# Scores and value products of two attention heads issued in turn in the halves of TensorE

## The chip, the cores and the metric

The kernel runs on the 8 cores of one Trainium2 chip. Every core runs the same program: core c computes the 128 frames of the output that begin at frame 128c, from a frame of 1,024 inputs that is padded with zeros ahead of the first one. Nothing is exchanged between cores. The metric is the device time of the slowest core, in microseconds (us).

## What is computed

One residual block over 1,024 frames of width 1,024. A normalised input goes through one projection; 8 heads of 64 do softmax attention over a band of chunks, 4 heads of 128 do a gated delta rule, both go through one output projection, and a SwiGLU layer follows. Cut to what the change touches:

```python
scores = jnp.einsum('bchqd,bckhd->bchqk', qc, kb) * (Dh ** -0.5)      # Dh = 64
scores = jnp.where(valid, scores + bias, -1e30)
p = jax.nn.softmax(scores, axis=-1)
out = jnp.einsum('bchqk,bckhd->bcqhd', p, vb)
...
v_new = u_n - w_n @ S                   # delta rule, one step a chunk
o = qd_n @ S + intra_n @ v_new
S = S * exp(gl_n) + kd_n.T @ v_new
```

All is float32. The first einsum is written out here with its indices in the order of its result.

## The kernel before

The program of a core has four stages: normalising and turning the input; 28 units of projection; the mixing loop; the output projection and the SwiGLU layer, whose weights come in units of 128 x 1,024 float32 (512 KB). Each weight unit is loaded by the SP queue into a ring of buffers, split by ScalarE (ACT, L421) and by VectorE or GpSimd (DVE, POOL, L425) into two parts that TensorE (PE) multiplies in its faster float32 format (L435).

The change lies in the mixing loop, nine rounds, i = 0 to 8. Each engine has a function for its share of a round (`mix_pe`, `mix_act`, `mix_dve`), executes it in the order in which it is written, and waits on semaphores for the others. Two kinds of work are woven together: the delta rule of 128 frames in each of the rounds 0 to 7 (with the preparation of the frames of the next round, called merge), and the attention of one head.

What TensorE does in a round, in order, with the line of the profile: scores of head i (`att_scores`, L1416; 64 rows of the array, 640 keys in pieces of 512 and 128); a merge product in the two diagonal quarters of the array (L1375, `merge_p`); the product of keys and state, which waits for VectorE's state of the round before (L1455); merge again (L1389, `merge_t`, behind VectorE's PP, L1005); five transposes of the probabilities of head i - 1 (`att_turn`, L1426, behind VectorE's scaling of SX, L1065); the products that give the new values (L1466, behind VectorE's DV, L1043); merge (L1396, L1379); five value products of head i - 2 (`att_pv`, L1437; all 128 rows, 64 columns of the array); the product for the state (L1477), which waits for ScalarE's copy VNEW (L750); merge (L1405, `merge_u`). In round 0 the scores stand behind L1375; in round 7 the delta rule's output (L1482, L1483) takes the place of the state's product; round 8 has the last transposes, value products of heads 6 and 7 and a sum (L1489).

VectorE in a round: PP (L1005), DV (L1043), merge (L1014), the scores plus bias into SX (L1050), PP (L1008), the state in four pieces with a merge step UT between the second and the third (L1059, L1021), reciprocal and scaling of the probabilities (L1063, L1065), a copy of head i - 2's output into Q (L1075, 64 rows) and, in even rounds from 4 on, the low part of a pair's mixed output (L1033). ScalarE: VNEW (L750), UT (L737), the turned probabilities PT (L759, one copy of 640 columns), the exponential (L762), and some splits of weights.

PSUM has eight banks of 512 float32 columns. The scores stand in bank 4 and a quarter of 5, the turned probabilities in bank 6 and a quarter of 7, the value products in the first quarter of bank 1. So one head's scores are there at a time.

The SP queue issues the loads of the last stage in a fixed order. Those into buffers that the mixing loop uses for other things wait in `unit_load` for the counts in `RAW_CLEAR`: two units for the last L1379 of the loop, three for scores and value products:

```python
RAW_CLEAR = ([((A["scores"], 4),), ((A["scores"], NHA),), ((A["scores"], NHA), (A["pv"], 2)), ((A["pv"], 6),)]
             + [((S["p_mm"], 2 * NT),)] * (RAW_LATE // 2) + [((S["new_mm"], NT),)] * (RAW_LATE // 2))
```

All further loads stand behind the one that waits for `pv` to reach 6.

Of the kernel before, what the change touches and what calls it, by code (L numbers as in the profile page):

```python
# [164 lines left out]
def hymba_block(nc, x, pad_mask, gate_cols, units, gain_mix, gain_q, gain_k, bias_rows, gain_att, conv_w, a_log, dt_bias,  # L165
                gain_dn, gain_ffn, gate_table, blocks, solved, solved_t, out):
    with ExitStack() as ctx:
# [6 lines left out]
        def overlapped(name, words, *layouts):  # L174

            got = []
            for layout in layouts:
# [91 lines left out]
             ("masked", "bias", "scores", "biased", "prob", "inv", "scaled", "turned", "pt", "pv", "ao", "sq", "sum", "ln",  # L269
# [110 lines left out]
        SCORE = 4 * HALF  # L380
        TURN = 6 * HALF
# [57 lines left out]
        with nc.Block() as block:  # L439
# [305 lines left out]
            def mix_act(act, i):  # L745
# [10 lines left out]
                if 1 <= i <= NHA:  # L756
                    act.wait_ge(A["turned"], i)
                    ge(act, A["pv"], i - 3)
                    act.activation(PT[:, (i - 1) % 3, :], ps_cols[:, TURN:TURN + KEYS], ACT.Copy).then_inc(A["pt"], 1)  # L759
# [276 lines left out]
            def mix_dve(dve, i):  # L1036
# [9 lines left out]
                if i < NHA:  # L1046
                    dve.wait_ge(A["scores"], i + 1)
                    dve.wait_ge(A["bias"], i + 1)
                    ge(dve, A["turned"], i - 3)
                    dve.tensor_tensor_reduce(SX[:, i % 4, :], ps_cols[:, SCORE:SCORE + KEYS], BIAS[:, i, :], -1.0, 3.0e38,  # L1050
                                             ALU.add, ALU.min, neg_max[:, i:i + 1]).then_inc(A["biased"], 1)
# [20 lines left out]
                for h in range(max(i - 2, 0), NHA if i == NHA else i - 1):  # L1072
                    rows = slice((h % 2) * DHA, (h % 2 + 1) * DHA)
                    dve.wait_ge(A["pv"], h + 1)
                    dve.tensor_copy(Q[rows, h // 2, :], ps_cols[rows, PV:PV + P]).then_inc(A["ao"], 1)  # L1075
# [333 lines left out]
            def att_scores(pe, i):  # L1409
                rows = slice((i % 2) * DHA, (i % 2 + 1) * DHA)  # L1410
                if i == 0:
                    pe.wait_ge(J["normed"], sums_to(NPROJ))
                    pe.wait_ge(evac_done, plain_to(NPROJ - 2))
                ge(pe, A["biased"], i)
                for first, last in ((0, HALF), (HALF, KEYS)):
                    mm = pe.matmul(ps_cols[:, SCORE + first:SCORE + last], Q[rows, i // 2, :], K[rows, i // 2, first:last],  # L1416
                                   start=True, stop=True)
                mm.then_inc(A["scores"], 1)

            def att_turn(pe, h):  # L1420
                pe.wait_ge(A["scaled"], h + 1)
                ge(pe, A["pt"], h)
                if h == 0:
                    pe.wait_ge(evac_done, plain_to(NPROJ - 1))
                for j in range(BAND):
                    mm = pe.transpose(ps_cols[:, TURN + j * P:TURN + (j + 1) * P], SX[:, h % 4, tokens(j)], ident[:, :])  # L1426
                mm.then_inc(A["turned"], 1)

            def att_pv(pe, h):
                rows = slice((h % 2) * DHA, (h % 2 + 1) * DHA)  # L1430
                pe.wait_ge(A["pt"], h + 1)
                ge(pe, A["ao"], h)
                if h == 0:
                    pe.wait_ge(J["free"], sides_to(NPROJ))
                for j in range(BAND):
                    first = j * P + (h % 2) * DHA
                    mm = pe.matmul(ps_cols[rows, PV:PV + P], V[:, h // 2, first:first + DHA], PT[:, h % 3, tokens(j)],  # L1437
                                   start=(j == 0), stop=(j == BAND - 1))
                mm.then_inc(A["pv"], 1)

            def mix_pe(pe, i):
                m = i + MERGED
                if 0 < i < NHA:
                    att_scores(pe, i)
# [45 lines left out]
                if i == NHA:  # L1490
                    att_pv(pe, NHA - 1)
# [174 lines left out]
```

## Time and profile before

| what | us |
| --- | --- |
| device time, median of 3 runs (lowest, highest) | 449.95 (448.65, 451.36) |
| profiled execution: span of the slowest core (7), first to last instruction | 448.1 |
| spans of the other cores | 438.3 to 443.4 |
| TensorE busy in the span (matmuls) | 405.6 |
| VectorE, ScalarE, GpSimd busy | 281.4, 255.4, 184.2 |
| mixing loop on core 7, first scores to output projection | 253.5 to 324.4 |

The record gives no time of its own for the profiled execution beyond its span; the three times are of other executions, and their median is 1.85 us above the span. Line numbers are those of the kernel before. In the profile a float32 matmul appears as two passes, so the ten passes of L1437 in a round are five matmuls. A chain of waits follows the work that ended last back to its beginning; a piece's start there is the end of the piece before it.

### The profile page before, as it was taken

To read this page: it belongs to the slowest core of one execution; us is meant where nothing else is said; L and a number is where in the kernel's file an instruction comes from. 1 tells how busy PE (TensorE), PEld (TensorE's weight loads), DVE (VectorE), ACT (ScalarE), POOL (GpSimd) and SP (SyncE) were. 2 spreads that over 40 slices of the span, in tenths; PEclk is the share of its full clock that TensorE was granted. 3 is DMA by queue.
4 is the path that set the end of the run, shared out by engine and by line. 5 is a ranking of instruction groups with operands and counts; after the bars stand their busy time and mean duration, and the time that the engine had idled before them with its cause. 6 is when DMAs were issued, how large, how long until landed. Compare 5 with 4: busy or idle time off the path is not lost.

```text
span 448.1 us, 6598 instructions; the slowest of 8 cores (438.3 to 448.1 us)
## 1 busy us (share of the span) xinstructions
PE 405.6 (91%) x2544; PEld 342.2 (76%) x2544; DVE 281.4 (63%) x395; ACT 255.4 (57%) x378; POOL 184.2 (41%) x121
## 2 busy tenths in 40 slices
PE   0699999979999798998899999999998899898986
PEld 0578678858887788997899888888776777686875
DVE  0772545454375545995321366656477999999993
ACT  2871766675657675363663323443674986596660
POOL 1260332355547622123321572202344475584860
PEclk9989999999999999999999999999998999999999
DMA  7940110262454225234933911001799999999941
GB/s 182 336 143 1 48 48 1 31 160 39 115 152 81 74 56 192 93 112 158 176 123 103 332 66 48 3 1 58 226 282 335 339 331 300 342 348 333 310 174 47
DMA packets 34814, 70.58 MB, mean 158 GB/s; under 512 B 16416, under 2 KB 16480, under 8 KB 34784
## 3 DMA queue, kind: packets, MB, share of 16 engines
q1 hardware_dynamic: 25456, 67.48, 48.2%
q10 hardware_dynamic: 9328, 2.68, 3.4%
q8 instruction: 20, 0.33, 0.3%
q14 instruction: 10, 0.08, 0.1%
HBM read 68.03 MB, written 2.13 MB: 157 GB/s over the span
## 4 chain that ended last, share of the span: by engine, by line
PE 44%; DVE 22%; DMA 17%; issue 6%; ACT 4%; POOL 3%; ACTq 2%; SPq 2%; DVEq 0%; POOLq 0%
PE ps L1289 16%; DVE SPLIT_X L425 11%; DMA BR<-gate_table 7%; PE ps L435 5%; DMA RAW_Y<-units 4%; DMA XIN<-x 3%; PE ps L1301 3%; DVE SPLIT_B L425 2%; PE ps L1437 2%; PE ps L1477 2%; PE ps L1416 2%; PE ps L1466 2%; PE ps L1227 2%; ACTq L467 2%; DMA RAW_B<-units 1%
## 5 line engine op out<-in xcount | busy, mean ns | idle before, releaser
L1289 PE MATMUL ps<-HT,SPLIT_B 128*128 128x512 f32 (+2 forms) x768 | 153.5, 357 | 3.3 <-DVE HT L903 2.4
L1289 PEld LDWEIGHTS ps<-HT,SPLIT_B 128*128 128x128 f32 x768 | 129.8, 190 | 18.9 <-DVE HT L903 2.6
L425 POOL TENSOR_TENSOR SPLIT_B<-RAW_B,SPLIT_B 128x1024 fp32r<-128x1024 f32 x18 | 43.2, 2402 | 108.2 <-ACT SPLIT_B L421 108.2
L435 PE MATMUL ps<-SPLIT_X,H2T 128*128 128x512 f32 (+1 forms) x204 | 45.4, 378 | 0.0
L435 PEld LDWEIGHTS ps<-SPLIT_X,H2T 128*128 128x128 f32 x204 | 36.5, 188 | 7.2 <-issue 0.3
L425 DVE TENSOR_TENSOR SPLIT_X<-RAW_Y,SPLIT_X 128x1024 fp32r<-128x1024 f32 x22 | 41.8, 1931 | 0.0
L425 POOL TENSOR_TENSOR SPLIT_X<-RAW_X,SPLIT_X 128x1024 fp32r<-128x1024 f32 x9 | 24.9, 2765 | 29.9 <-ACT SPLIT_X L421 29.9
L421 ACT ACTIVATE SPLIT_X<-RAW_Y 128x1024 fp32r<-128x1024 f32 x29 | 29.7, 1054 | 5.3 <-DMA RAW_Y<-units 4.9
L435 PE MATMUL ps<-SPLIT_X,HIDT 128*128 128x512 f32 x96 | 24.2, 398 | 2.3 <-DVE SPLIT_X L425 2.3
L421 ACT ACTIVATE SPLIT_B<-RAW_B 128x1024 fp32r<-128x1024 f32 x21 | 22.1, 1057 | 6.2 <-DMA RAW_B<-units 5.8
L750 ACT ACTIVATE VNEW<-ps 128x512 f32<-128x512 f32 x8 | 4.8, 597 | 35.9 <-PE ps L1466 35.9
L1301 PE MATMUL ps<-HO,RAW_B 128*128 128x128 f32 (+1 forms) x192 | 24.2, 278 | 0.0
L1219 PE MATMUL ps<-ident,XN 128*128 128x128 f32 x64 | 12.0, 350 | 13.4 <-DVE XN L897 13.3
L935 DVE SCALAR_TENSOR_TENSOR DV<-ps,taps,DV 128x1023 f32<-128x1023 f32 (+2 forms) x12 | 15.4, 1282 | 13.6 <-ACT DV L676 13.3
L425 POOL TENSOR_TENSOR SPLIT_X<-RAW_Y,SPLIT_X 128x1024 fp32r<-128x1024 f32 x7 | 19.9, 2844 | 8.3 <-ACT SPLIT_X L421 8.2
L935 DVE SCALAR_TENSOR_TENSOR DK<-ps,taps,DK 128x1023 f32<-128x1023 f32 (+2 forms) x12 | 15.4, 1282 | 12.2 <-ACT DK L676 11.9
L1301 PEld LDWEIGHTS ps<-HO,RAW_B 128*128 128x128 f32 x192 | 22.6, 191 | 0.2
L435 PEld LDWEIGHTS ps<-SPLIT_X,HIDT 128*128 128x128 f32 x96 | 17.4, 188 | 6.4 <-DVE SPLIT_X L425 3.1
L1219 PEld LDWEIGHTS ps<-ident,XN 128*128 128x128 f32 x64 | 10.3, 186 | 15.3 <-issue 12.5
L435 PE MATMUL ps<-SPLIT_B,H2T 128*128 128x512 f32 (+1 forms) x84 | 19.2, 382 | 1.9 <-DVE H2T L1082 1.9
L972 DVE SCALAR_TENSOR_TENSOR DD<-GR,gcum,causal 128x128 f32<-128x128 f32 x32 | 11.4, 417 | 15.0 <-DMA BR<-gate_table 15.0
L425 POOL TENSOR_TENSOR SPLIT_X<-RAW_B,SPLIT_X 128x1024 fp32r<-128x1024 f32 x4 | 11.9, 2985 | 20.6 <-ACT SPLIT_X L421 20.6
(222 smaller groups left out, 793.0 us busy)
## 6 DMA issues: line engine op xcount, KB each, us to landing
RAW_B<-units SPq DMA_DIRECT2D x43, 512.0 KB, 6.3
RAW_Y<-units SPq DMA_DIRECT2D x39, 512.0 KB, 14.4
RAW_X<-units SPq DMA_DIRECT2D x20, 512.0 KB, 14.9
XIN<-x SPq DMA_DIRECT2D x8, 512.0 KB, 13.5
BIAS<-bias_rows SPq DMA_DIRECT2D x8, 320.0 KB, 7.8
GR<-gate_table SPq DMA_DIRECT2D x8, 256.0 KB, 5.7
BR<-gate_table SPq DMA_DIRECT2D x8, 256.0 KB, 6.6
gain_mix_bc<-gain_mix ACTq DMA_DIRECT2D x1, 512.0 KB, 8.3
```

Source lines behind the costliest of these rows:

```text
L421: act.activation(split(j, 0), raw(j), ACT.Copy).then_inc(hi_act, 1)
L425: eng.tensor_tensor(split(j, 1), raw(j), split(j, 0).bitcast(F32), ALU.subtract).then_inc(lo_pool if lo_on_pool(j) else lo_dve, 1)
L435: mm = pe.matmul(o, left(part), right(other)[:, n * o.shape[-1]:(n + 1) * o.shape[-1]], start=(first and part == 0 and other == 0), stop=( ...
L467: sp.dma_start(tile[cols, :, :, cols].rearrange("r m h c -> r (m h) c"), at[b]).then_inc(done, 16)
L935: dve.scalar_tensor_tensor(out=part, in0=unit_ps(t, d), scalar=tap(t, d), in1=part, op0=ALU.mult, op1=ALU.add).then_inc(conv_tap if d < CO ...
L972: dve.scalar_tensor_tensor(out=DD[:, m % 2, h, :], in0=GR[:, m % 2, h, :], scalar=gcum[:, m, h:h + 1], in1=causal[:, :], op0=ALU.subtract, ...
L1219: mm = pe.transpose(ps[:, norm_bank(m) + k // 4, tokens(k % 4)], XN[:, m % 2, tokens(k)], ident[:, :])
L1227: mm = pe.matmul(ps[0:2 * NGATE, 2 + half, :].rearrange("p (m c) -> p m c", c=P), w, HT[:, 4 * half:4 * half + 4, other, k, :], start=(k = ...
L1289: mm = pe.matmul(ps[:, bank, col:col + (m1 - m0) * P].rearrange("p (m c) -> p m c", c=P), split(t, part)[:, tokens(k)], HT[:, m0:m1, other ...
L1301: mm = pe.matmul(ps[:, unit_bank(t), 0:HALO + P - first], raw(t)[:, tokens(k)], HO[:, k, first:HALO + P], start=(k == 0), stop=(k == KT - 1))
L1416: mm = pe.matmul(ps_cols[:, SCORE + first:SCORE + last], Q[rows, i // 2, :], K[rows, i // 2, first:last], start=True, stop=True)
L1437: mm = pe.matmul(ps_cols[rows, PV:PV + P], V[:, h // 2, first:first + DHA], PT[:, h % 3, tokens(j)], start=(j == 0), stop=(j == BAND - 1))
```

## The change

Two heads 2p and 2p + 1 are treated as a pair. Their scores are issued in one go, in rounds 0, 2, 4 and 6, as six matmuls that alternate between the upper and lower 64 rows of the array; their value products in one go, in rounds 3, 5, 7 and 8, as ten matmuls that alternate between the left and right 64 columns. Scores of both heads are now in PSUM at once: head 2p in bank 4 and a quarter of 5, head 2p + 1 in the rest of 5 and half of 6. The fourth matmul of a pair writes to bank 5 as the first one did, and waits for the first (`tail`). The turned probabilities move to bank 7 and, the last quarter of them, to bank 1 beside the value products; so ScalarE's copy is in two pieces, transposes wait for the copy of a pair's output (`ao`), and value products wait until the copy of the turned probabilities of one more head is done (`pt`). VectorE copies a pair's output at once. Where value products stood ahead of the state's product they now stand behind it.

```diff
-        SCORE = 4 * HALF
-        TURN = 6 * HALF
+        SCORES = (4 * HALF, 4 * HALF + KEYS)
+        TURNED = ((7 * HALF, 0, BAND - 1), (1 * HALF + P, BAND - 1, BAND))
...
-                    act.activation(PT[:, (i - 1) % 3, :], ps_cols[:, TURN:TURN + KEYS], ACT.Copy).then_inc(A["pt"], 1)
+                    for at, first, last in TURNED:
+                        pt = act.activation(PT[:, (i - 1) % 3, first * P:last * P], ps_cols[:, at:at + (last - first) * P], ACT.Copy)
+                    pt.then_inc(A["pt"], 1)
...
-                for h in range(max(i - 2, 0), NHA if i == NHA else i - 1):
-                    rows = slice((h % 2) * DHA, (h % 2 + 1) * DHA)
-                    dve.wait_ge(A["pv"], h + 1)
-                    dve.tensor_copy(Q[rows, h // 2, :], ps_cols[rows, PV:PV + P]).then_inc(A["ao"], 1)
+                if i >= 3 and (i % 2 or i == NHA):
+                    pair = NPAIR - 1 if i == NHA else (i - 3) // 2
+                    dve.wait_ge(A["pv"], 2 * pair + 2)
+                    dve.tensor_copy(Q[:, pair, :], ps_cols[:, PV:PV + P]).then_inc(A["ao"], 2)
...
-                ge(pe, A["biased"], i)
-                for first, last in ((0, HALF), (HALF, KEYS)):
-                    mm = pe.matmul(ps_cols[:, SCORE + first:SCORE + last], Q[rows, i // 2, :], K[rows, i // 2, first:last],
+                ge(pe, A["biased"], 2 * pair)
+
+                for n, (half, first, last) in enumerate(((0, HALF, KEYS), (1, 3 * P, KEYS), (0, 0, 2 * P), (1, 0, 3 * P // 2),
+                                                         (0, 2 * P, HALF), (1, 3 * P // 2, 3 * P))):
+                    rows, at = HALVES[half], SCORES[half]
+                    if n == 3:
+                        pe.wait_ge(A["tail"], pair + 1)
+                    mm = pe.matmul(ps_cols[:, at + first:at + last], Q[rows, pair, :], K[rows, pair, first:last],
                                    start=True, stop=True)
...
+                ge(pe, A["ao"], 2 * ((h - 1) // 2))
...
+                pe.wait_ge(A["pt"], min(2 * pair + 3, NHA))
+                ge(pe, A["ao"], 2 * pair)
                 for j in range(BAND):
...
+                    for half, rows in enumerate(HALVES):
+                        first = j * P + half * DHA
+                        mm = pe.matmul(ps_cols[rows, PV:PV + P], V[:, pair, first:first + DHA],
+                                       PT[:, (2 * pair + half) % 3, tokens(j)], start=(j == 0), stop=(j == BAND - 1))
+                        if j == BAND - 1:
+                            mm.then_inc(A["pv"], 1)
...
-                if 0 < i < NHA:
-                    att_scores(pe, i)
+                if 0 < i < NHA and i % 2 == 0:
+                    att_scores(pe, i // 2)
...
-                if i >= 2:
-                    att_pv(pe, i - 2)
                 if i < NT:
                     pe.wait_ge(S["new"], i + 1)
...
+                if i >= 3 and i % 2:
+                    att_pv(pe, (i - 3) // 2)
```

TensorE before, from the merge product of round 4 to the key product of round 5 (PT and V: value products; K and Q: scores):

```order
L1379 MATMUL ps<-TT,NL 64x64 x4
L1437 MATMUL ps<-PT,V 64x128 x5
L1477 MATMUL ps<-VNEW,DK 128x128 x4
L1405 MATMUL ps<-UT,PP 64x64 x4
L1416 MATMUL ps<-K,Q 128x512
L1416 MATMUL ps<-K,Q 128x128
L1375 MATMUL ps<-TT,NL 64x32 x8
L1455 MATMUL ps<-STATE,KN 128x128 x4
```

TensorE with the change, the same place: round 4 ends without value products and round 5 begins without scores:

```order
L1381 MATMUL ps<-TT,NL 64x64 x4
L1488 MATMUL ps<-VNEW,DK 128x128 x4
L1407 MATMUL ps<-UT,PP 64x64 x4
L1377 MATMUL ps<-TT,NL 64x32 x8
L1468 MATMUL ps<-STATE,KN 128x128 x4
```

Between the state's product and the key product that needs the state, three batches are gone and only the two merge products stand there.

TensorE with the change, from the merge product of round 5 to the key product of round 6:

```order
L1381 MATMUL ps<-TT,NL 64x64 x4
L1488 MATMUL ps<-VNEW,DK 128x128 x4
L1449 MATMUL ps<-PT,V 64x128 x10
L1407 MATMUL ps<-UT,PP 64x64 x4
L1423 MATMUL ps<-K,Q 128x128
L1423 MATMUL ps<-K,Q 128x256 x2
L1423 MATMUL ps<-K,Q 128x192
L1423 MATMUL ps<-K,Q 128x256
L1423 MATMUL ps<-K,Q 128x192
L1377 MATMUL ps<-TT,NL 64x32 x8
L1468 MATMUL ps<-STATE,KN 128x128 x4
```

Here a pair's value products and the next pair's scores both stand between the state's product and the key product; the value products have moved behind L1488.

## Rows read from the trace of the kernel before

**Rows 1.** The page's head.
```profile
span 448.1 us, 6598 instructions; the slowest of 8 cores (438.3 to 448.1 us)
```
**Rows 2.** Chain of waits, mixing loop's ends (start us, us, what, instructions).
```profile
253.52 1.27 PE ps L1416 x4
255.38 1.09 PE ps L1466 x8
...
315.97 1.16 PE ps L1466 x8
324.42 5.68 PE ps L435 x24
```
**Rows 3.** Chain of waits from round 4 to round 5.
```profile
289.62 0.89 PE ps L1466 x8
...
291.56 1.24 PE ps L1437 x10
292.80 1.09 PE ps L1477 x8
293.88 0.60 PE ps L1405 x8
294.49 1.27 PE ps L1416 x4
295.76 0.58 PE ps L1375 x16
296.35 1.09 PE ps L1455 x8
297.44 0.58 PE ps L1389 x16
298.02 0.70 PE ps L1426 x5
```
**Rows 4.** Timeline of TensorE at L1375, 10 ns from 295.69 (start, us, instructions).
```profile
295.69 0.25 PE L1375 MATMUL ps<-TT,NL 64*64 64x32 f32 x2
```
**Rows 5.** Timeline of TensorE at L1405, 10 ns from 293.81.
```profile
293.81 0.27 PE L1405 MATMUL ps<-UT,PP 64*64 64x64 f32 x1
```
**Rows 6.** Weight loads of L1437, mixing loop (xcount | busy us, mean ns | idle before).
```profile
L1437 PEld LDWEIGHTS ps<-PT,V 128*64 128x64 f32 x80 | 8.5, 136 | 1.4 <-issue 0.9
```
**Rows 7.** Timeline of VectorE, rounds 4 and 5 (and the scaling of round 3).
```profile
286.31 1.20 DVE L1065 TENSOR_SCALAR SX<-SX,row_inv 128x640 f32<-128x640 f32 x1
...
294.87 0.59 DVE L1059 SCALAR_TENSOR_TENSOR STATE<-STATE,EXL,ps 128x128 f32<-128x128 f32 x2
...
295.57 0.55 DVE L1065 TENSOR_SCALAR SX<-SX,row_inv 128x640 f32<-128x640 f32 x1
...
296.23 0.33 DVE L1033 SCALAR_TENSOR_TENSOR MIXS<-Q,gain_att_col,MIXS 128x128 fp32r<-128x128 f32 x1
296.49 0.34 DVE L1005 TENSOR_SCALAR PP<-ps,row_mask 128x128 f32<-128x128 f32 x1
```
**Rows 8.** Timeline of ScalarE, round 5.
```profile
299.65 0.60 ACT L750 ACTIVATE VNEW<-ps 128x512 f32<-128x512 f32 x1 [6.61 <-PE ps L1466]
...
300.62 0.71 ACT L759 ACTIVATE PT<-ps 128x640 f32<-128x640 f32 x1
```
**Rows 9.** Chain of waits at the mixing loop's end, rounds 7 and 8.
```profile
318.37 0.42 PE ps L1482 x2
...
320.35 0.55 PE ps L1426 x5
...
322.13 1.06 PE ps L1489 x2
```
**Rows 10.** The SP queue, loads of units at the loop's end (timeline).
```profile
314.13 4.59 SPq L405 DMA_DIRECT2D RAW_X<-units  x3
```
**Rows 11.** The SP queue's waits, 285 to 335 us (us in total, times, longest).
```profile
SPq L405 <- PE ps L1437: 3.4, 1, 3.4
```
**Rows 12.** SwiGLU stage: busy of PE, PEld, DVE, ACT, POOL, then clock, DMA share, GB/s.
```profile
395.00:415.00 20.00, 18.70 (x84) 14.91 (x83) 20.00 (x11) 14.73 (x16) 13.74 (x6) 1.00 1.01 340
```

More of the change, by code:

```diff
@@ L268, in hymba_block @@
         A = {n: sem("att_" + n) for n in
-             ("masked", "bias", "scores", "biased", "prob", "inv", "scaled", "turned", "pt", "pv", "ao", "sq", "sum", "ln",
+             ("masked", "bias", "tail", "scores", "biased", "prob", "inv", "scaled", "turned", "pt", "pv", "ao", "sq", "sum", "ln",
               "rs", "hi", "lo")}
@@ L1049, in mix_dve @@
                     ge(dve, A["turned"], i - 3)
-                    dve.tensor_tensor_reduce(SX[:, i % 4, :], ps_cols[:, SCORE:SCORE + KEYS], BIAS[:, i, :], -1.0, 3.0e38,
+                    dve.tensor_tensor_reduce(SX[:, i % 4, :], ps_cols[:, SCORES[i % 2]:SCORES[i % 2] + KEYS], BIAS[:, i, :], -1.0, 3.0e38,
                                              ALU.add, ALU.min, neg_max[:, i:i + 1]).then_inc(A["biased"], 1)
@@ L1407, in merge_u, with att_scores @@
                 mm.then_inc(S["u_mm"], 1)
-            def att_scores(pe, i):
-                rows = slice((i % 2) * DHA, (i % 2 + 1) * DHA)
-                if i == 0:
+            def att_scores(pe, pair):
+                if pair == 0:
                     pe.wait_ge(J["normed"], sums_to(NPROJ))
-                    pe.wait_ge(evac_done, plain_to(NPROJ - 2))
-                ge(pe, A["biased"], i)
-                for first, last in ((0, HALF), (HALF, KEYS)):
-                    mm = pe.matmul(ps_cols[:, SCORE + first:SCORE + last], Q[rows, i // 2, :], K[rows, i // 2, first:last],
+                    pe.wait_ge(evac_done, plain_to(NPROJ - 1))
+                ge(pe, A["biased"], 2 * pair)
[5 more added lines that the diff above has]
+                    mm = pe.matmul(ps_cols[:, at + first:at + last], Q[rows, pair, :], K[rows, pair, first:last],
                                    start=True, stop=True)
-                mm.then_inc(A["scores"], 1)
+                    if n == 0:
+                        mm.then_inc(A["tail"], 1)
+                mm.then_inc(A["scores"], 2)
             def att_turn(pe, h):
@@ L1422, in att_turn, with att_pv @@
                 ge(pe, A["pt"], h)
[L1423 to L1432, printed above, removed]
+                ge(pe, A["ao"], 2 * ((h - 1) // 2))
                 if h == 0:
                     pe.wait_ge(J["free"], sides_to(NPROJ))
-                for j in range(BAND):
[L1436 to L1439, printed above, removed]
+                for at, first, last in TURNED:
+                    for j in range(first, last):
+                        mm = pe.transpose(ps_cols[:, at + (j - first) * P:at + (j - first + 1) * P], SX[:, h % 4, tokens(j)],
+                                          ident[:, :])
+                mm.then_inc(A["turned"], 1)
+            def att_pv(pe, pair):
+                pe.wait_ge(A["pt"], min(2 * pair + 3, NHA))
+                ge(pe, A["ao"], 2 * pair)
+                for j in range(BAND):
+                    for half, rows in enumerate(HALVES):
[4 more added lines that the diff above has]
+                            mm.then_inc(A["pv"], 1)
             def mix_pe(pe, i):
                 m = i + MERGED
-                if 0 < i < NHA:
-                    att_scores(pe, i)
+                if 0 < i < NHA and i % 2 == 0:
+                    att_scores(pe, i // 2)
                 if m < NT:
@@ L1490, in mix_pe @@
                 if i == NHA:
-                    att_pv(pe, NHA - 1)
+                    att_pv(pe, NPAIR - 1)
             def h2_turn(pe, half):
```

## The prediction

> **What bounds the kernel now.** I read the chain of waits first. From the first scores at 253.52 us to the output projection at 324.42 us [rows 2] it runs through TensorE almost alone: a full round, from one batch of new values (289.62) to the next (298.72, where the transposes that begin at 298.02 end), takes 9.10 us, and its pieces are TensorE's batches end to end with no wait between them [rows 3]. So in this loop, 70.90 us long, a batch that gets shorter shortens the round, until another engine is late. A round holds one batch of scores, 1.27 us, and one of value products, 1.24 us [rows 3]; each uses half of the array. The last stage is another matter: from 395 to 415 us VectorE is busy all the time and the DMA share is 1.01 at 340 GB/s [rows 12]. It can only start sooner, not run faster, and its loads start when the loop lets go of buffers [rows 10, 11].
>
> **Do two halves run at once?** The trace before has one batch that alternates between halves, the diagonal quarters of L1375. In the first 10 ns of it two matmul passes have started [rows 4]; at L1405, in one quarter, one has [rows 5]. Sixteen passes take 0.58 us at L1375, eight take 0.60 us at L1405 [rows 3], though a pass of L1375 streams 32 columns and one of L1405 64. So alternating quarters do run side by side, passes of the second starting before the first matmul's second pass. For the scores (halves of the rows, all columns) and for the value products (halves of the columns, all rows) no row shows it; the bounds are full overlap and none.
>
> **The change, part by part.**
> - *Scores of a pair.* With no overlap 2 x 1.27 = 2.54 us; with full overlap 1.27, since each half streams one head's 640 columns. I take 1.50: the fourth matmul waits for the first (`tail`) through TensorE's pipeline and a semaphore, at most some 0.25 us (a pass takes 0.27 from its start to its end [rows 5]). I lean to overlap because the rows of the two heads are as separate as at L1375.
> - *Value products of a pair.* None: 2 x 1.24 = 2.48 us; full: 1.24. I take 1.30. Weight loads of L1437 already run under the passes before them: 80 loads of 136 ns leave 1.4 us idle [rows 6]. The Trainium skill, "TensorE: Matmul & The Clock Gate", Part 3 (The mechanism), says that a weight load overlaps with running matmuls only where its group of rows differs, and that matmuls start and end in strict order; the two column halves share all their rows. By it these products would gain nothing, which is the second rival. Rows 6 and rows 4 speak against its strict reading. The same part gives 2.38 for three column tiles and 3.07 for four row tiles; an estimate from that page would be 1.57 and 1.65 us here, and a total of some 447.3 us.
> - *Rounds that lose their scores* (odd ones). Up to the end of the state's product a round without value products takes 291.56 - 289.62 + 1.09 = 3.03 us from its new values [rows 3]. Before, merge, scores and merge filled 0.60 + 1.27 + 0.58 us until the key product; now that product waits for VectorE's state, which ends at 295.46, 1.58 us after the state's product (293.88) [rows 3, 7]. So 1.27 us less work brings the key product only 2.47 - 1.63 = 0.84 us forward. Behind it VectorE is late: state 1.58, reciprocal and scaling to 296.12 (0.66), low part 0.33 in rounds from 4 on, PP 0.34 [rows 7], then merge 0.58 and transposes 0.70 [rows 3]. The scaling is 0.55 us or 1.20 us [rows 7]; I take 1.20 for round 2, where a split of weights runs on GpSimd as before, 0.55 else.
>   Steps from new values to new values: round 0 to 1: 3.03 + 1.63 + 1.09 + 0.58 + 0.70 = 7.0. Round 2 to 3: 3.03 + 1.58 + 0.66 + 0.65 + 0.34 + 0.05 + 1.28 = 7.6. Round 4 to 5: 3.03 + 1.58 + 0.66 + 0.33 + 0.34 + 0.05 + 1.28 = 7.3. Round 6 to 7 has no merge any more: 3.03 + 1.63 + 1.09 and DV 0.75 (315.97 less the end of the key product) = 6.5; I take 6.6. The 0.05 is a semaphore.
> - *Rounds that get both batches.* TensorE bound: 3.03 + 1.30 + 0.60 + 1.50 + 0.58 + 1.09 + 0.58 + 0.70 = 9.4 (rounds 3 to 4 and 5 to 6); without value products 8.1 (round 1 to 2). The state runs under 3.4 us of batches there.
> - *The added wait on `pt`.* The value products need one more copy by ScalarE, which starts behind VNEW and UT: 299.65 + 0.60, UT, then PT from 300.62 [rows 8]. In two pieces I put PT at 0.85 (0.71 plus the fixed part of a second instruction, bounded by 0.71 twice): ready 2.8 us after the new values began, and the value products now stand 3.03 us after. Nothing in rounds 3 and 5. Behind the waiting products would be queued merge and the next scores.
> - *Rounds 7 and 8.* Before: 8.45 us from the new values (315.97) to 324.42 [rows 2]. Now the value products no longer fill ScalarE's time: new values 1.16, then VNEW 0.60 and PT 0.85 with semaphores, 1.5 in all; products 1.30; output 1.98 (318.37 to 320.35) [rows 9]; ScalarE's squaring, taken as VNEW, 0.75 with semaphores, over the transposes (0.55) [rows 9]; sum 1.06 [rows 9]; products 1.30. Together 9.1.
> - *The added wait on `ao`* before transposes: the copy of a pair follows the scaling by 0.3 us, which is over when the transposes come in rounds 4 and 6, and in round 8 it lies under the output's 1.98. Nothing. The late scores of round 0 wait for the last projection copied out: nothing seen to be late.
> - *Start:* 255.38 - 253.52 = 1.86 [rows 2], plus 0.23 for the longer first batch: 2.1.
>
> **The sum.** 2.1 + 7.0 + 8.1 + 7.6 + 9.4 + 7.3 + 9.4 + 6.6 + 9.1 = 66.6 us against 70.90: 4.3 us less. Gross, four pairs save 4 x (1.04 + 1.18) = 8.9; about half is given back to VectorE's state and to rounds 7 and 8.
>
> **Does it reach the end?** The output projection follows the loop at once [rows 2]. In the SP queue the load that waits for the sixth head's value products was held 3.4 us [rows 11] to about 318.4. Pair 2's products now end 1.98 + 0.75 + 1.06 + 1.30 = 5.1 us before the loop's end of 320.1, at 315.0: 3.4 us sooner. The two units issued ahead of it from 314.13 [rows 10] (512 KB each, 1.5 us at 340 GB/s [rows 12]) need only scores that now come a round earlier and the merge of round 6, so they are through by then: up to 2.4 us more. Loads lead by 3.4 to 5.8, the loop by 4.3. I pass on 4.3.
>
> The profiled execution's span is 448.1 [rows 1], so 443.8; the median of the runs shown stands 1.85 above that span, and I put the gain against it: 449.95 - 4.3 = **445.6 us**. A measurement of this kernel tells 0.5% (2.25 us) from no change.
>
> **Rivals.**
> - *A, the forecast*, both overlap: 445.6, own range 443.5 to 447.7 (scores 1.27 to 1.6, products 1.24 to 1.4, the scaling 0.65 slower or faster in three rounds, 1.3 us between runs). Chance 0.60.
> - *B, one kind does not overlap.* Value products: 1.18 more at four places (rounds 3, 5, 7, 8), 4.7: 450.3, chance 0.15, the page's rule above. Scores: 1.04 at four places, 4.2: 449.8, chance 0.07. For: no row shows such halves. Against: L1375.
> - *C, neither overlaps: slower.* TensorE then takes both batches one after the other in rounds 3 to 6 while VectorE's state makes it wait in rounds 2, 4 and 6: 4.3 less 8.9, so 454.5. 
> - *D, the last stage gives it back:* the loop is shorter, but loads or VectorE, both full [rows 12], start no sooner than half of it: 448. For: one late load holds all others. Against: that load moves too. Chance 0.11.
>
> **Range and chances.** 443.4 to 451.0 holds nearly all of A, most of B and D; C and the edges are left out, under 2 in 10. Faster by over 0.5% (under 447.7): 0.54 of A and 0.04 of D, 0.58. Within: 0.33 (B, the rest of D and A). Slower: 0.09 (C, and the upper edge of B).
>
> **What would show it.** Scores: twelve passes of a pair in 1.3 to 1.6 us, two starting within 10 ns. Value products: twenty passes in 1.25 to 1.4. Key products of odd rounds preceded by a wait for VectorE's STATE or PP. Steps alternating near 7.3 and 9.4. New values of round 7 followed by about 1.5 us in which TensorE waits for PT. The load behind `pv` 6 about 3.4 us sooner. I am wrong if a pair takes twice a head's time, if steps of even rounds stay near 9, or if the loop is 4 us shorter and the end is not.

## The result and the profile after

The changed kernel takes 453.94 us (median of 4 executions, 449.36 to 454.71), the kernel before 449.30 us beside it: a ratio of 1.0123 with an interval of 1.0069 to 1.0176. It is slower, by more than the 0.5% that a measurement tells from no change; 445.6 us was forecast. Ratios here compare only those executions that the record counts as fast for their own kernel, so slow ones of either kernel are left out. The profiled execution was the quickest of the four, 449.36 us. Its page's head:

```profile
span 447.6 us, 6632 instructions; the slowest of 8 cores (434.4 to 447.6 us)
```

The chain of waits of this core, core 5, from the state's product of round 2 to the scores of round 4, and the two batches of a pair two rounds later (start us, us, what). Value products are now L1449, scores L1423, the merge on the diagonal quarters L1391, VectorE's scaling L1067:

```profile
270.56 1.10 PE ps L1488 x8
...
273.33 0.04 DVE SX L1067
273.37 2.37 issue
275.74 0.35 DVE PP L1007
276.09 0.04 issue
276.13 1.06 PE ps L1391 x16
277.19 1.26 PE ps L1437 x5
278.45 1.71 PE ps L1479 x8
...
282.05 2.00 PE ps L1488 x8
284.06 2.15 PE ps L1449 x20
286.21 0.60 PE ps L1407 x8
286.81 1.39 PE ps L1423 x8
...
301.36 1.24 PE ps L1449 x20
302.60 0.60 PE ps L1407 x8
303.21 1.39 PE ps L1423 x8
```

Two things stand here. From 301.36 on a pair's twenty value passes take 1.24 us and its scores 1.39 us; one head alone took 1.24 and 1.27 before [rows 3]. So the halves do run at once. But in round 3 the chain leaves TensorE for VectorE's scaling, and afterwards every batch takes nearly twice its time: new values 1.71 us instead of 0.89, a pair's value products 2.15 instead of 1.24. The windows of core 5 say why (busy us of PE, PEld, DVE, ACT, POOL, then granted clock, DMA share, GB/s):

```profile
271.70:275.70 4.00, 2.30 (x32) 1.93 (x32) 3.96 (x7) 1.35 (x3) 2.34 (x1) 0.99 0.01 4
275.70:285.90 10.20, 9.77 (x67) 9.04 (x69) 3.41 (x10) 3.60 (x7) 1.77 (x1) 0.50 0.00 1
285.90:289.90 4.00, 4.00 (x54) 3.35 (x50) 2.11 (x7) 0.40 (x1) 0.58 (x1) 1.00 0.01 4
```

For 10.2 us TensorE is granted half its clock, 1.2 GHz. Such a stretch is called a fall below. Six of the eight cores show one at this place, for 3.4, 6.8 or 10.2 us; in the kernel before no core shows one in the loop. Core 7 has none, so its rows show the change without the clock. Its TensorE there (timeline; in brackets the idle time before, and what ended it):

```profile
269.40 0.66 PE L1377 MATMUL ps<-TT,NL 64*64 64x32 f32 x16 [0.51 <-DVE UT L1023]
269.98 1.16 PE L1468 MATMUL ps<-STATE,KN 128*128 128x128 f32 x8
272.77 0.66 PE L1391 MATMUL ps<-PP,UT 64*64 64x32 f32 x16 [1.63 <-DVE PP L1007]
```

TensorE stands still for 0.51 us and, 1.7 us of work later, for 1.63 us. (The 2.37 us of the chain are VectorE's scaling; the first part of it lies beside the key product. The expectations below give this wait as "about 2.4 us"; on TensorE it is 1.63.) PP waits behind the scaling on VectorE, whose timeline in core 7 stands here with GpSimd's split of a weight tile:

```profile
269.76 2.34 POOL L425 TENSOR_TENSOR SPLIT_B<-RAW_B,SPLIT_B 128x1024 fp32r<-128x1024 f32 x1 [8.79 <-ACT SPLIT_B L421]
269.96 2.49 DVE L1067 TENSOR_SCALAR SX<-SX,row_inv 128x640 f32<-128x640 f32 x1
```

and the same pair before the change, in round 2:

```profile
275.72 2.35 POOL L425 TENSOR_TENSOR SPLIT_B<-RAW_B,SPLIT_B 128x1024 fp32r<-128x1024 f32 x1 [8.81 <-ACT SPLIT_B L421]
277.23 1.20 DVE L1065 TENSOR_SCALAR SX<-SX,row_inv 128x640 f32<-128x640 f32 x1
```

Read the ends. Before, the split ends at 278.07 and the scaling at 278.43; after, at 272.10 and 272.45. In both the scaling ends 0.35 to 0.36 us behind the split, whenever it began. It makes next to no way while the split runs, so its time is what is left of the split plus 0.36: 0.84 + 0.36 = 1.20, and 2.14 + 0.35 = 2.49. The Trainium skill, "SBUF — State Buffer", section "Who interferes with whom", has VectorE and GpSimd share a pair of ports that one instruction holds to its end while the other waits, with a scaling of this form among those that can take it; the two pairs of rows agree.

Steps from new values to new values on core 7, with the forecast in brackets: 7.26 (7.0), 7.97 (8.1), **8.86 (7.6)**, 9.21 (9.4), 7.19 (7.3), 9.21 (9.4), 6.75 (6.6), and 8.83 (9.1) to the output projection; the start 1.97 (2.1). The loop, from the first scores to the first L435, takes 67.25 us there; with a fall of the clock it takes 68.87 to 72.71. On core 5 round 3 to 4 takes 12.75 us.

Step 0 to 1 takes 7.26 us on core 7 and on three others. On the remaining four it takes 7.78 to 8.20 us, since the scaling of round 0 meets another instruction of GpSimd, an addition for the bias. In core 2:

```profile
248.58 1.54 POOL L600 TENSOR_TENSOR BIAS<-BIAS,PADB 128x640 f32<-128x640 f32 x1
248.73 1.73 DVE L1067 TENSOR_SCALAR SX<-SX,row_inv 128x640 f32<-128x640 f32 x1
250.78 0.66 PE L1391 MATMUL ps<-PP,UT 64*64 64x32 f32 x16 [0.87 <-DVE PP L1007]
```

The scaling ends 0.34 us behind the addition; on core 7 it takes 0.55 us. Before, the same scaling took up to 1.73 us (core 4), but the step was 7.96 us on six of eight cores, at scalings from 0.55 to 1.44 us: TensorE still had work in that time.

The last stage, from the first L435 to the end, takes 124.6 to 124.7 us on all eight cores; before, 120.2 to 122.2 on five and 123.7 on three. Two things lengthen it. VectorE's two low parts at the loop's end, core 7 after:

```profile
314.53 2.41 POOL L425 TENSOR_TENSOR SPLIT_X<-RAW_X,SPLIT_X 128x1024 fp32r<-128x1024 f32 x1 [1.58 <-ACT SPLIT_X L421]
315.57 1.52 DVE L1035 SCALAR_TENSOR_TENSOR MIXS<-Q,gain_att_col,MIXS 128x128 fp32r<-128x128 f32 x1
317.12 2.83 POOL L425 TENSOR_TENSOR SPLIT_X<-RAW_X,SPLIT_X 128x1024 fp32r<-128x1024 f32 x1 [0.17 <-ACT SPLIT_X L421]
317.62 2.48 DVE L1035 SCALAR_TENSOR_TENSOR MIXS<-Q,gain_att_col,MIXS 128x128 fp32r<-128x128 f32 x1
```

and before:

```profile
322.81 2.37 POOL L425 TENSOR_TENSOR SPLIT_X<-RAW_X,SPLIT_X 128x1024 fp32r<-128x1024 f32 x1 [0.26 <-ACT SPLIT_X L421]
324.78 0.54 DVE L1033 SCALAR_TENSOR_TENSOR MIXS<-Q,gain_att_col,MIXS 128x128 fp32r<-128x128 f32 x1
325.85 0.34 DVE L1033 SCALAR_TENSOR_TENSOR MIXS<-Q,gain_att_col,MIXS 128x128 fp32r<-128x128 f32 x1
```

The same collision: 1.52 and 2.48 us instead of 0.54 and 0.34. Each low part that began beside a split ends 0.14 or 0.15 us behind it. And some 17 us later TensorE waits for H2T (its timeline in core 7, and the windows around it):

```profile
332.04 4.61 PE L435 MATMUL ps<-SPLIT_B,H2T 128*128 128x512 f32 x12 [1.87 <-DVE H2T L1084]
```

```profile
331.10:332.80 1.70, 0.76 (x3) 0.67 (x4) 1.67 (x4) 1.13 (x2) 1.44 (x1) 1.00 0.93 328
332.80:336.20 3.40, 3.40 (x9) 2.65 (x9) 2.60 (x3) 0.00 (x0) 0.95 (x1) 0.50 1.03 359
336.20:345.00 8.80, 8.80 (x41) 7.07 (x41) 7.12 (x7) 7.78 (x11) 1.66 (x1) 1.00 1.01 346
```

Again half the clock behind a wait, on all eight cores; before, on the three that take 123.7 us. A wait alone does not settle it, though. In round 7 the change adds two more (core 7):

```profile
304.38 1.16 PE L1468 MATMUL ps<-STATE,KN 128*128 128x128 f32 x8 [1.02 <-DVE STATE L1061]
308.87 1.31 PE L1449 MATMUL ps<-PT,V 128*64 128x128 f32 x20 [1.39 <-ACT VNEW L750]
```

All eight cores have these two, and on none the clock falls behind them.

### The profile page after: what moved, and what is told of

Read it like the earlier page. It is cut to its first block, busy times and chain, and to the rows that moved or that the text cites. A ratio compares the mean times of both kernels' runs of the same rounds, so it can differ in the third digit from the quotient of the medians.

```text
span 447.6 us, 6632 instructions; the slowest of 8 cores (434.4 to 447.6 us)
## 1 busy us (share of the span) xinstructions
PE 403.6 (90%) x2560; PEld 342.3 (76%) x2560; DVE 286.1 (64%) x391; ACT 255.5 (57%) x386; POOL 185.7 (41%) x121
## 4 chain that ended last, share of the span: by engine, by line
PE 50%; DVE 23%; DMA 7%; issue 7%; ACT 6%; POOL 3%; ACTq 2%; SPq 0%; DVEq 0%; POOLq 0%
PE ps L1291 21%; DVE SPLIT_X L425 12%; PE ps L435 5%; DMA BR<-gate_table 4%; PE ps L1303 3%; DMA XIN<-x 3%; PE ps L1488 2%; PE ps L1479 2%; DVE SPLIT_B L425 2%; PE ps L1229 2%; DVE DV L937 2%; ACTq L467 2%; PE ps L1468 1%; PE ps L1221 1%; PE ps L1449 1%
## 5 line engine op out<-in xcount | busy, mean ns | idle before, releaser
L435 PE MATMUL ps<-SPLIT_X,H2T 128*128 128x512 f32 (+1 forms) x204 | 45.4, 378 | 0.0
L425 DVE TENSOR_TENSOR SPLIT_X<-RAW_Y,SPLIT_X 128x1024 fp32r<-128x1024 f32 x22 | 44.0, 2032 | 0.0
L435 PEld LDWEIGHTS ps<-SPLIT_X,H2T 128*128 128x128 f32 x204 | 36.5, 188 | 7.2 <-issue 0.3
L435 PE MATMUL ps<-SPLIT_X,HIDT 128*128 128x512 f32 x96 | 24.8, 401 | 4.5 <-DVE SPLIT_X L425 4.5
L1221 PE MATMUL ps<-ident,XN 128*128 128x128 f32 x64 | 12.9, 368 | 13.7 <-DVE XN L899 13.7
L435 PEld LDWEIGHTS ps<-SPLIT_X,HIDT 128*128 128x128 f32 x96 | 17.3, 188 | 9.4 <-DVE SPLIT_X L425 6.2
L435 PE MATMUL ps<-SPLIT_B,H2T 128*128 128x512 f32 (+1 forms) x84 | 19.2, 383 | 1.9 <-DVE H2T L1084 1.9
L974 DVE SCALAR_TENSOR_TENSOR DD<-GR,gcum,causal 128x128 f32<-128x128 f32 x32 | 14.0, 498 | 8.4 <-DMA BR<-gate_table 8.4
```

Of the source, the lines that this page charges most:

```text
L425: eng.tensor_tensor(split(j, 1), raw(j), split(j, 0).bitcast(F32), ALU.subtract).then_inc(lo_pool if lo_on_pool(j) else lo_dve, 1)
L435: mm = pe.matmul(o, left(part), right(other)[:, n * o.shape[-1]:(n + 1) * o.shape[-1]], start=(first and part == 0 and other == 0), stop=( ...
L974: dve.scalar_tensor_tensor(out=DD[:, m % 2, h, :], in0=GR[:, m % 2, h, :], scalar=gcum[:, m, h:h + 1], in1=causal[:, :], op0=ALU.subtract, ...
L1221: mm = pe.transpose(ps[:, norm_bank(m) + k // 4, tokens(k % 4)], XN[:, m % 2, tokens(k)], ident[:, :])
```

## The experiments

**Theory 1:** the scaling of round 2 falls on GpSimd's split; TensorE, whose odd rounds now have no scores to fill the wait, stands still, and its clock falls. **Theory 2, the rival:** two heads at once by themselves draw the clock down. **Theory 3:** the last stage takes the rest back, by the collision at the loop's end and by the clock. In the table the loop is the mean of 8 cores, "wait" is TensorE's wait for PP where the scaling meets the first split, "late fall" the one near 17 us into the last stage; the last stage is given without and with it, on cores that show no other fall. "none" says that no such core is there. ScalarE makes five splits of the output projection's weights, and GpSimd works on each right behind it; a schedule lists the rounds of the five, (2, 3, 5, OWN, NT) in both kernels, where OWN is 7 and NT, 8, is the loop's end.

| kernel | wait, us | cores with a fall in the loop | loop, us | last stage, us | cores with late fall | ratio to before |
|---|---|---|---|---|---|---|
| before | 0 | 0 | 70.95 | 120.2 to 122.2; 123.7 | 3 | 1 |
| the change | 1.63 | 6 | 69.89 | none; 124.6 to 124.7 | 8 | 1.0123 [1.0069, 1.0176] |
| change_again | 1.62 | 6 | 69.67 | 123.0; 124.6 | 4 | 1.0153 [1.0090, 1.0216] |
| values_paired | 0.87 | 0 | 67.05 | 122.9; 124.5 | 4 | 0.9858 [0.9792, 0.9925] |
| scores_paired | 0.59 | 2 | 73.21 | 122.1; 123.7 | 3 | 1.0048 [0.9974, 1.0121] |
| split_round1 | 0.81 | 1 | 66.90 | 121.2 to 123.2; 124.6 to 124.7 | 3 | 0.9942 [0.9894, 0.9991] |
| filled_wait | filled | 1 | 68.30 | 121.2 to 123.1; 124.6 to 124.9 | 3 | 0.9970 [0.9915, 1.0024] |
| split_round7 | 1.62 | 7 | 69.94 | 122.1; 123.7 | 2 | no interval |
| values_moved | 0 | 0 | 66.79 | 120.5; 123.7 | 4 | 0.9973 [0.9909, 1.0037] |
| values_filled | 0 | 0 | 66.89 | 120.4 to 122.2; none | 0 | 0.9900 [0.9818, 0.9982] |
| change_cleared | 0 | 0 | 65.95 | 120.9 to 122.2; none | 0 | 0.9795 [0.9752, 0.9837] |
| values_cleared | 0 | 0 | 66.20 | 121.2 to 122.9; none | 0 | 0.9854 [0.9790, 0.9917] |
| before_filled | 0 | 0 | 70.90 | 120.2 to 122.2; none | 0 | 0.9983 [0.9908, 1.0059] |

In several executions two or four cores also show a granted clock of 0.81 through most of the last stage (values_moved: cores 0 to 3); those cores are left out of the column of the last stage. split_round7 was timed in three executions only (447.39 to 452.99 us).

**One half of the change alone: values_paired.** Value products in pairs, scores one head at a time. The edit, cut to the place of the call:

```diff
...
-                if i >= 2:
-                    att_pv(pe, i - 2)
+                if i >= 3 and i % 2:
+                    att_pv(pe, (i - 3) // 2)
...
```

> The kernel before with the value products alone paired; scores stay one head a round, turned probabilities stay in banks 6 and 7. Theory 1 (TensorE starves behind VectorE's scaling in rounds without scores, and the granted clock then falls to 1.2 GHz): scores cover the state in every round, so no step is over 9.3 us, no core shows a fall of the clock in the loop, the loop takes 66 to 67.5 us on all cores (70.9 before) and the total is 2.5 to 4.5 us under the kernel before. Theory 2 (two heads at once in the array bring the clock down by themselves): falls in the loop on most cores, loop 69 us or more. Theory 3 (the loop is no matter, the last stage takes back what it gets): loop as in theory 1, but 124.6 us from its end to the end of the span instead of 120 to 124, and no gain in the total.

1.4% faster, with no fall in the loop on any core. The scaling still meets the split (2.43 us), but a batch of scores stands in round 3 and covers part of it; TensorE waits 0.87 us (its timeline, core 3):

```profile
266.20 0.66 PE L1389 MATMUL ps<-PP,UT 64*64 64x32 f32 x16 [0.87 <-DVE PP L1005]
```

So two heads' value products at once do not draw the clock down. The last stage, 122.9 us without and 124.5 with the late fall, is lengthened as in the change.

**The other half: scores_paired.** The change with value products one head at a time, in every round, the edit cut in the same way:

```diff
...
-                if i >= 3 and i % 2:
-                    att_pv(pe, (i - 3) // 2)
+                if i >= 2:
+                    att_pv(pe, i - 2)
...
```

> The changed kernel with value products of one head a round again; scores stay paired. Theory 1: rounds 1, 3, 5 and 7 have no scores, so TensorE waits for VectorE as in the changed kernel, 8 to 10 us for the step from round 2 to 3, the clock falls in the loop on most cores, and the loop takes 70 us or more, no better than before. Theory 2: fewer falls than with both paired, since the pairs' value products are gone. Theory 3: the last stage is as long as in the changed kernel, 124 to 125 us.

No gain that can be measured. The loop is longer than before: on core 0, 72.6 us, of which 10.74 (before 8.38) lie between the new values of round 7 and the output projection; of the steps only 4 to 5 (8.61 against 9.09) and 6 to 7 (7.99 against 8.17) are clearly shorter. Two cores show a fall in the loop, one of them behind the waits of round 3, 0.51 and 0.59 us, and not most cores as theory 1 expected: its premise, a long wait for PP, did not come about. The last stage missed theory 3 too, with 122.1 and 123.7 us instead of 124 to 125. The two low parts meet no split here (0.35 us each), and TensorE begins with H2T 16.0 us into the last stage instead of 16.9 in the change.

**The collision moved: split_round1.** The change with the first split one round earlier, where a pair's scores stand ahead of the wait:

```diff
-                if i in (2, 3, 5, OWN, NT):
-                    hi_part(act, W_OUT + (2, 3, 5, OWN, NT).index(i))
+                for n, at in enumerate((1, 3, 5, OWN, NT)):
+                    if at == i:
+                        hi_part(act, W_OUT + n)
```

> The changed kernel with one move: ScalarE's split of the first unit of the output projection, and with it GpSimd's half of that split, in round 1 instead of round 2. Theory 1: the scaling of round 2 takes 0.55 us instead of 2.49 us, the step from round 2 to 3 is 7.0 to 7.3 us instead of 8.85 to 9.78 us, no core shows a fall of the clock in the loop, loop 65 to 66 us. Theory 2: the clock falls in the loop as before, steps of 10 to 12 us from round 3 to 4. Theory 3: loop as in theory 1, total gains less than 1 us on the changed kernel because the last stage gets longer.

The split now meets the scaling of round 1, which takes 2.49 us: step 1 to 2 is 8.86 us, step 2 to 3 7.16, and the loop 66.9 us where 65 to 66 was expected. The move itself saves 0.8 us (the two steps sum to 16.02 instead of 16.83), but behind the wait, now 0.81 us, no core's clock falls any more, and 1.2% slower becomes 0.6% faster. The one fall left stands on core 7 behind the wait of 1.02 us in round 7. Where one split stands decides the sign of this change.

**The wait filled: filled_wait.** The collision stays; five matmuls of identity by HO, whose result nothing reads, stand in TensorE's wait:

```diff
+                if i == 3:
+                    for _ in range(5):
+                        pe.matmul(ps_cols[:, 6 * HALF + 2 * P:7 * HALF], ident[:, :], HO[:, :, :].rearrange("p k c -> p (k c)")[:, 0:2 * P], start=True, stop=True)
```

> The changed kernel with five added float32 matmuls of 256 columns (about 2.1 us) on TensorE in round 3, between the product of keys and state and the merge product that waits for VectorE; their results are not used. Theory 1: VectorE is as late as in the changed kernel (step from round 2 to 3 of 8.85 us, at most 9.2 us) but TensorE does not idle, so the clock stays at 2.4 GHz in the loop on all or nearly all cores and the step from round 3 to 4 is 9.2 us everywhere; loop 67 to 68 us. Theory 2: the clock falls all the same. Theory 3: no change of the total beyond 1 us.

This parts the wait from the clock. Core 4's TensorE there:

```profile
266.54 1.16 PE L1468 MATMUL ps<-STATE,KN 128*128 128x128 f32 x8
267.54 2.32 PE L1472 MATMUL ps<-HO,ident 128*128 128x256 f32 x10
269.79 0.66 PE L1391 MATMUL ps<-PP,UT 64*64 64x32 f32 x16
```

The step grows by 0.46 us, to 9.32, for work that is of no use; yet no core shows a fall there, step 3 to 4 is 9.21 on all eight, and the kernel is no longer slower than before. The one fall left stands in round 0 to 1, behind waits of 0.51 and 0.61 us. So the clock was a cost of its own. In the mean core's loop the falls of rounds 2 to 4 cost 2.3 us in the change and 1.6 in change_again (steps 2 to 3 and 3 to 4 together, less the 18.07 us that they take without a fall), and 1.5 to 4.5 on a core that has one; the collision costs 1.7 in step 2 to 3 on every core (8.86 against 7.16).

**The change again: change_again**, unedited.

> The change once more, unedited, for a second interval and a second look at the cores. Theory 1 (VectorE's scaling in round 2 takes 2.49 us beside GpSimd's split, TensorE waits about 2.4 us, and on most cores its granted clock is then 0.5 for 3.4 to 10.2 us): the fall stands at the same place, step 2 to 3 at 8.8 to 8.9 us, on about 6 of 8 cores and not always on the same ones; the loop is 67.3 to 67.9 us on cores without a fall and 69 to 73 with one; last stage 124.6 us on all or nearly all; ratio about 1.01. A fault of one execution only: falls on 0 to 2 cores, ratio about 1.00.

The same place, again 6 of 8 cores, not the same ones (2 and 5 have none); 1.5% slower. Four cores show no late fall and take 123.0 us, four show it and take 124.6: so the late fall costs 1.6 us, and 0.9 us over the 122.1 of the kernel before is left that has nothing to do with the clock.

**The collision at the loop's end: split_round7.** The change with schedule (2, 3, 5, OWN, OWN), the fifth split in round 7.

> The change with the fifth split of weights taken in round 7 beside the fourth, so that none runs on GpSimd at the loop's end. Collision theory of the last stage: VectorE's mixed_lo there takes again about 0.5 and 0.35 us instead of 1.52 and 2.48, and the last stage is 122.1 us on a core whose granted clock doesn't fall in it and 123.7 on one where it does (change: 123.0 and 124.6). Rival, the last stage is longer since loads come in another order: 123.0 and 124.6 still. The loop is as in the change: 67.3 to 67.9 us without a fall, and a fall behind round 2 on most cores.

The low parts on VectorE are short again (core 4):

```profile
320.87 0.34 DVE L1036 SCALAR_TENSOR_TENSOR MIXS<-Q,gain_att_col,MIXS 128x128 fp32r<-128x128 f32 x1
321.73 0.35 DVE L1036 SCALAR_TENSOR_TENSOR MIXS<-Q,gain_att_col,MIXS 128x128 fp32r<-128x128 f32 x1
```

and the last stage is 122.1 and 123.7 us: the 0.9 us was this collision. The loop is that of the change; six cores show the fall behind round 2, and a seventh shows one in step 0 to 1.

**Values alone, splits moved: values_moved.** values_paired with schedule (3, 3, 5, OWN, OWN).

> Only the value products in pairs, and the first split of weights taken from round 2 to round 3. If the scaling beside the split is what makes step 2 to 3 long (8.80 us with the values alone in pairs), that step comes to about 7.9 and the loop from 67.1 to about 66.2 us, with no fall of the clock in it; last stage unchanged at 122.1 to 124.5. About 0.7 us more than the values alone give, so a ratio of 0.983 to 0.986 against before. If not, the loop stays at 67.1 and the ratio at 0.986; if round 3 is now the late one, step 3 to 4 grows from 9.10 by up to 1.9 and nothing is won.

Half a miss. Step 2 to 3 is 7.86 as expected, but the end of the loop grows from 7.45 to 8.21 us, so the loop is 66.8 and not 66.2. ScalarE now makes two splits there, and TensorE's sum waits 0.98 us for ScalarE's squares ORS (core 0):

```profile
309.82 2.00 ACT L421 ACTIVATE SPLIT_X<-RAW_X 128x1024 fp32r<-128x1024 f32 x2
312.65 1.13 PE L1491 MATMUL ps<-ORS,ones 128*128 128x512 f32 x2 [0.98 <-ACT ORS L755]
```

The ratio is worse than without the move, in a run where four of the profiled execution's cores show the clock of 0.81; what the move alone is worth in time stays open.

**The late wait filled: values_filled.** values_moved and six filler matmuls, at two places:

```diff
+            def filler(pe, times):
+                for _ in range(times):
+                    pe.matmul(ps_cols[:, 0:2 * P], ident[:, :], HO[:, :, :].rearrange("p k c -> p (k c)")[:, 0:2 * P],
+                              start=True, stop=True)
...
+                                filler(pe, 2)
                                 h2_turn(pe, 0)
...
+                filler(pe, 4)
```

> As the run with the values in pairs and the split in round 3, with six more matmuls of identity by HO (256 columns, into a bank that nothing reads then): two ahead of the first transposes of H2, four ahead of the feed-forward part. They add work and no result. If TensorE's wait for H2T in the last stage is what the fall of the clock at about 17 us behind the first output projection follows, that fall is gone from the cores that have it, and the last stage is 122.1 us on all 8 instead of 123.7 on half of them: the mean of the cores 0.6 to 0.8 us shorter. If the fall has another cause, it stays on 3 to 8 cores and the time doesn't change.

TensorE's wait for H2T falls from 1.88 to 0.16 us (core 0, behind the filler L1497), and the late fall is gone:

```profile
322.29 1.89 PE L1497 MATMUL ps<-HO,ident 128*128 128x256 f32 x8
324.35 3.02 PE L435 MATMUL ps<-SPLIT_B,H2T 128*128 128x512 f32 x12 [0.16 <-DVE H2T L1083]
```

The same twelve passes took 4.61 us above, under the fall. In all four kernels with this filler no core of 32 shows the late fall; without it 3 to 8 cores of 8 do, save in split_round7 with 2.

**All three causes out of the way: change_cleared.** The whole change, schedule (3, 3, 5, OWN, OWN), and the six filler matmuls.

> The whole change, with the three things that theories 1 and 3 name taken out of its way: the first split of weights in round 3, the fifth in round 7, and six filler matmuls in the last stage's waits. If these three are all that failed, what is left is the forecast: step 2 to 3 about 7.2 us instead of 8.86, step 3 to 4 at 9.2 on every core, no fall of the clock in the loop, loop 65.5 us (forecast 66.6), last stage 120.4 to 122.2 us where no other fall comes; 5.4 us less in the loop than before, so a ratio of 0.983 to 0.989. If two heads at once draw the clock down by themselves, falls stay in the loop on several cores, and the ratio stays near 1.01. If the split in round 3 makes another engine late, step 3 to 4 grows past 9.5.

2% faster than before, the lowest ratio of all: 442.7 us against 452.2 on the same chip (medians of the executions compared). No fall in the loop on any core; step 2 to 3 is 7.16 us, 3 to 4 is 9.21; the loop is 65.55 us on its shortest core and 65.95 in the mean, the last stage back at 122.1. Its TensorE in round 3 (core 0) has lost the wait for PP and keeps the one of 0.51 us:

```profile
271.48 0.65 PE L1378 MATMUL ps<-TT,NL 64*64 64x32 f32 x16 [0.51 <-DVE UT L1024]
272.07 1.16 PE L1469 MATMUL ps<-STATE,KN 128*128 128x128 f32 x8
273.16 0.66 PE L1392 MATMUL ps<-PP,UT 64*64 64x32 f32 x16
```

Theory 2 falls here: the same pairs of heads, and the full clock throughout the loop. The waits of 1.02 and 1.39 us in round 7 are there too. They stand on all 56 cores of the seven kernels with paired scores, and the clock falls behind the first of them on one.

**Its controls.** values_cleared is values_paired with schedule (3, 3, 5, OWN, NT) and the filler:

> Only the value products in pairs, the first split in round 3, the fifth where it was (behind the loop), and the six filler matmuls. Loop 66.0 us: steps 7.86 and 9.10 as with the split moved, and 7.45 from round 7 on as with the values alone in pairs (8.21 with the fifth split in round 7). Last stage 120.4 to 122.2 us. Ratio 0.984 to 0.990; if the scores in pairs are worth nothing once the values are, the same time as the whole change cleared, if they are worth what the loops say, 0.5 us more.

The loop is as expected, 65.96 us at best. The last stage is not: 122.9 us on most cores, where 120.4 to 122.2 was expected, though none shows the late fall. The fifth split still stands at the loop's end, and the low parts take 1.4 and 2.5 us. The intervals of its ratio, 0.9854, and of change_cleared's, 0.9795, overlap, so what paired scores add to the time is not settled. In the mean loop it is 0.25 us: on cores where nothing else is late they save 0.70 us in steps 0 to 1 and 2 to 3 and 0.67 in 4 to 5, but the end of the loop takes 8.83 instead of 7.45 us. values_filled has change_cleared's schedule and filler, and differs from it only in the scores and what they bring with them: there they are worth 0.94 us of the loop, and the intervals overlap again. before_filled is the kernel before with the filler:

> The kernel before with the six filler matmuls alone, as a control: what of the last two gains comes from the filler and not from the pairs. Loop unchanged at 70.9 us; the fall at about 17 us behind the first output projection, on 3 of 8 cores in the kernel before, gone; so 0 to 0.7 us shorter, ratio 0.998 to 1.001.

No difference that can be told: the gain of change_cleared is not the filler's.

## Why the prediction was wrong

- *Overlap: right.* 1.24 us (taken 1.30) for values and 1.39 (taken 1.50) for scores; rivals B and C, no overlap of one kind or of both, fell. The rule weighed there, the Trainium skill's "TensorE: Matmul & The Clock Gate", Part 3 (The mechanism), that a weight load overlaps with running matmuls only where its group of rows differs, would by the prediction's strict reading have given 2.48; the trace shows 1.24.
- *Steps: right but one on core 7.* Seven terms and the start missed core 7 by at most 0.3 us. On other cores a second one missed, and core 7 was luck: step 0 to 1, forecast as 7.0 us with a scaling of 0.55, takes 7.6 us in the mean of the change's cores and 8.0 in change_again, by the collision with GpSimd's addition. The two waits of rounds 7 and 8, and "nothing" for the added wait on `ao`, held too.
- *The step that failed: "The scaling is 0.55 us or 1.20 us; I take 1.20 for round 2".* A duration was carried over that was no duration of the instruction, but what remained of another engine's. The change brings the scaling forward to 0.2 us behind the split's start, and it takes 2.49 us. That is 1.3 us in step 2 to 3, 8.86 us for 7.6; with the split elsewhere (change_cleared) the step is 7.16.
- *What was left out: the clock.* The prediction's own steps put new waits into TensorE's stream (VectorE's state is late in rounds 2, 4 and 6) and priced each at its length. All its batch times were rows at a granted clock of 1.00. Behind waits of 0.51 and 1.63 us the clock fell on 12 of 16 cores (18 of 24 with split_round7), for 3.4 to 10.2 us; behind 0.51 and about 0.6 (scores_paired) on 1 of 8 at that place, behind 0.51 alone (change_cleared, steps 2 to 3 and 4 to 5) on none, and behind 1.02 and 1.39 on 1 of 56. Three more falls stand in step 0 to 1 of other runs, behind 0.51 and 0.54 to 1.02. Why it falls on some cores and not on others stays open. Core 5 lost 4.45 us by it (loop 71.70 against 67.25).
- *"I pass on 4.3" to the end: wrong for this kernel, not for its reason.* Rival D had loads or VectorE hold the start. The load behind the sixth head's value products left the queue 2.6 us sooner after the first scores on core 7 (forecast 3.4), the loop ended 3.65 sooner, and with causes removed the last stage is as long as before (change_cleared 122.1) behind a loop 5.0 us shorter in the mean. What took time back was the collision, 0.9 us, and the late fall, 1.6 us on five cores more than before.

The sum over the profiled executions: loop 69.89 against 70.95, last stage 124.63 against 122.37, so 1.2 us more in the mean core where 4.3 less was forecast. Of the 3.3 us by which the mean loop exceeds the forecast's 66.6, 2.3 are the falls of rounds 2 to 4, 1.3 the scaling of round 2 and 0.6 step 0 to 1; the other steps and the start came out 0.9 shorter than forecast.

The time is that of the slowest core, and there is more in it than this. The cores' mean span over the executions that the ratios compare is 443.6 us (8 executions of the change) against 440.9 (29 of the kernel before), 2.7 more; and the slowest core stands 9.2 us above the mean instead of 5.8. Falls that hit some cores and not others would do that, but the second difference hangs on which executions are compared: over all 11 on record of the change and 54 of the kernel before (without three in which one die shows 0.80 to 0.87) the mean grows by 1.8 us and the distance from 7.3 to 8.9. The two profiled executions of the change had the two highest mean clocks of the eight (0.983; the others 0.961 to 0.982), which fits more or longer falls in the others, but no trace of those shows where.

## What to carry to other kernels

A duration that differs from round to round is often another engine's: compare ends before carrying it over, and recompute it when either instruction moves. When work is packed tighter on the busiest engine, ask not only how long its new waits are but what its clock does behind them, and keep other work in them; here moving two weight splits and filling the last stage's waits turned 1.2% slower into 2% faster. Where all cores must finish, a cost that hits some cores in turn can count for more than its mean.

## What the runs showed of the hardware

- Two column halves of TensorE that share all 128 rows run fully side by side: twenty passes in 1.24 us where ten of one half took 1.24; two row halves take 1.39 us where one took 1.27.
- VectorE's scaling (one input, 128x640) ends 0.34 to 0.36 us, and its low part (two inputs, 128x128) 0.14 or 0.15 us, behind an instruction of GpSimd that was running when it began; of the five splits shown beside them, four took 2.34 to 2.41 us and one 2.83.
- The granted clock fell from 1.00 to 0.50 inside a dense loop behind two waits of 0.51 and 1.63 us with 1.7 us of work between them, on 18 of 24 cores, and stayed there for 3.4, 6.8 or 10.2 us although TensorE was busy nearly all the time (9.77 of 10.20 us on core 5). Work without use in the second wait (2.25 us) kept the clock there on all eight cores. Behind waits of 1.02 and 1.39 us with some 3 us between them it fell on 1 of 56.
